# Softmax denominators of differential attention, both maps summed on VectorE

## The diff under test

VectorE now adds all 1024 columns of P into one accumulator at each step of part B; item L, its products with ones and the VectorE additions of its bank are gone, so L2 comes at a fixed slot, four after the chunk's last step. The small transfers to DRAM and back (reciprocals, subnorm and norm factors) are issued on SyncE's queue in slots of their own instead of on GpSimd's, which waited for each in line. In a slot the single items now precede the job products. Two work tiles move into free parts of KA.

```diff
@@ make_plan
         for c in BCH:
             r = s - 64 * c
-            if 4 <= r <= 64 and r % 4 == 0:
-                specials.append(Item("L", (c, r // 4 - 1), 1, s))
-        l15 = [...]
-        for c in l15:
-            it = Item("L2", c, 1, s)
-            plan.at[("L2", c)] = it
-            specials.append(it)
+            if r == 68:
+                specials.append(Item("L2", c, 1, s))
@@ build_slots
         elif kind == "L2":
             dve[e + 2].append(("RL", it))
-            pool[e + 3].append(("RL", it))
+            sp[e + 3].append(("LW", it))
+            sp[e + 6].append(("LR", it))
             dve[e + 10].append(("DD", it))
         elif kind == "MS":
             act[e + 2].append(("MS", it))
             pool[e + 3].append(("MS", it))
+            sp[e + 4].append(("MW", it))
+            sp[e + 7].append(("MR", it))
...
+            sp[e + 4].append(("RW", it))
+            sp[e + 6].append(("RB", it))
@@ att_tensor (the loop over PLAN.jobs[s] now stands behind that over PLAN.single[s])
-            if it.kind == "L":
-                c, q = it.key
-                n0 = 64 * c + 4 * q
-                p.wait_ge(f.a_p, n0 + 4)
-                for i in range(4):
-                    ins = p.e.matmul(out[32 * i:32 * i + 32, :], lhsT=g.ones_b[:, 0:32], rhs=f.P[(n0 + i) % RP][:, 512:1024], start=True, stop=True)
-                ins.then_inc(f.p_l, 1)
...
             elif it.kind == "L2":
+                acc = f.acc[(it.n - 1) % 2]
                 p.wait_ge(f.v_acc, 64 * it.n)
-                p.wait_ge(f.v_l, 16 * it.n)
-                for i in range(4):
-                    p.e.matmul(out[:, i:i + 1], lhsT=f.acc1[it.n % 2][:, i * 128:(i + 1) * 128], rhs=g.ones_f[:, 0:1], start=True, stop=True)
-                    ins = p.e.matmul(out[:, 4 + i:5 + i], lhsT=f.acc2[it.n % 2][:, i * 128:(i + 1) * 128], rhs=g.r32_f[:, 0:1], start=True, stop=True)
+                for i in range(8):
+                    ins = p.e.matmul(out[:, i:i + 1], lhsT=acc[:, i * 128:(i + 1) * 128], rhs=g.ones_f[:, 0:1], start=True, stop=True)
@@ att_scalar (before an exponential overwrites a tile P)
                 a.wait_ge(f.v_acc, b_count(old))
-                a.wait_ge(f.p_l, PLAN.at[("L", (old // 64, old % 64 // 4))].n)
@@ att_vector
                 v.wait_ge(f.v_acc, nb - 1)
-                v.e.tensor_tensor(out=acc[:], in0=acc[:], in1=P[:, 0:512], op=ALU.add).then_inc(f.v_acc, 1)
+                v.e.tensor_tensor(out=acc[:], in0=acc[:], in1=P[:], op=ALU.add).then_inc(f.v_acc, 1)
...
-            elif what == "L":
-                c, q = it.key
-                acc = f.acc2[(it.n + 15) // 16 % 2]
-                v.wait_ge(f.p_l, it.n)
...
-                    v.e.tensor_tensor(out=acc[:], in0=acc[:], in1=B, op=ALU.add).then_inc(f.v_l, 1)
@@ att_pool (MS and RR likewise)
-            elif what == "RL":
-                pool.wait_ge(f.v_rl, i.n)
-                pool.e.dma_start(out=g.l_scr.ap()[i.n - 1], in_=g.w.rl[:]).then_inc(g.w.d_trip, 16)
-                g.w.trips += 1
-                pool.wait_ge(g.w.d_trip, 16 * g.w.trips)
...
```

More of the change, by code:

```diff
@@ L90, in consts_vector @@
     v.e.memset(g.ones_f[:], 1.0)
-    v.e.memset(g.r32_f[:], 1.0 / 32)
-    v.e.memset(g.ones_b[:], 1.0)
     v.e.memset(g.half_n[:], -0.5)
@@ L378 @@
 QAT = {KORD.index(t): i for i, t in enumerate(OWN) if i}
-HOLD = {"QA": 4, "QB": 4, "QT": 4, "G": 2, "KX": 2, "KY": 2, "VB": 2, "L": 2, "L2": 4, "MS": 4, "YA": 2, "YB": 2, "WO": 2, "NF": 4, "GT": 4, "UP": 2, "DN": 2, "NL": 4}
+HOLD = {"QA": 4, "QB": 4, "QT": 4, "G": 2, "KX": 2, "KY": 2, "VB": 2, "L2": 4, "MS": 4, "YA": 2, "YB": 2, "WO": 2, "NF": 4, "GT": 4, "UP": 2, "DN": 2, "NL": 4}
 def is_b(n):
@@ L520, in make_plan @@
             r = s - 64 * c
-            if 4 <= r <= 64 and r % 4 == 0:
-                specials.append(Item("L", (c, r // 4 - 1), 1, s))
-        l15 = [c for c in BCH if ("L", (c, 15)) in plan.at and ("L2", c) not in plan.at and plan.at[("L", (c, 15))].last is not None and plan.at[("L", (c, 15))].last + 4 <= s]
-        for c in l15:
-            it = Item("L2", c, 1, s)
-            plan.at[("L2", c)] = it
-            specials.append(it)
+            if r == 68:
+                specials.append(Item("L2", c, 1, s))
         for c in [c for c in BCH if ("L2", c) in plan.at and plan.at[("L2", c)].last is not None and plan.at[("L2", c)].last + 12 == s]:
@@ L623, in build_slots @@
         e = it.last
-        if kind in ("KX", "KY", "VB", "L"):
+        if kind in ("KX", "KY", "VB"):
             dve[e + 2].append((kind, it))
@@ L763, in wait_bank @@
         return
-    sem = {"QA": f.v_qa, "QB": f.v_qb, "QT": f.v_qt, "G": f.a_g, "KX": f.v_kx, "KY": f.v_ky, "VB": f.v_vb, "L": f.v_l, "L2": f.v_rl, "MS": f.a_ms, "YA": f.v_ya, "YB": f.v_yb,
+    sem = {"QA": f.v_qa, "QB": f.v_qb, "QT": f.v_qt, "G": f.a_g, "KX": f.v_kx, "KY": f.v_ky, "VB": f.v_vb, "L2": f.v_rl, "MS": f.a_ms, "YA": f.v_ya, "YB": f.v_yb,
            "WO": f.v_wo, "DN": f.v_dn, "NF": f.a_nf, "NL": f.a_nl, "GT": f.v_gt, "UP": f.v_up}[pr.kind]
@@ L769, in done_sem @@
 def done_sem(f, kind):
-    return {"QA": f.p_qa, "QB": f.p_qb, "QT": f.p_qt, "G": f.p_g, "KX": f.p_kx, "KY": f.p_ky, "VB": f.p_vb, "L": f.p_l, "L2": f.p_l2, "MS": f.p_ms, "YA": f.p_ya, "YB": f.p_yb,
+    return {"QA": f.p_qa, "QB": f.p_qb, "QT": f.p_qt, "G": f.p_g, "KX": f.p_kx, "KY": f.p_ky, "VB": f.p_vb, "L2": f.p_l2, "MS": f.p_ms, "YA": f.p_ya, "YB": f.p_yb,
             "WO": f.p_wo, "DN": f.p_dn, "NF": f.p_nf, "NL": f.p_nl, "GT": f.p_gt, "UP": f.p_up}[kind]
@@ L932, in att_tensor @@
                         ins.then_inc(f.p_h, 1)
[L933 to L938, removed]
         for it in PLAN.single[s]:
@@ L941, in att_tensor @@
             out = bank_ap(g, it.bank)
-            if it.kind == "L":
-                c, q = it.key
-                n0 = 64 * c + 4 * q
-                p.wait_ge(f.a_p, n0 + 4)
-                for i in range(4):
-                    ins = p.e.matmul(out[32 * i:32 * i + 32, :], lhsT=g.ones_b[:, 0:32], rhs=f.P[(n0 + i) % RP][:, 512:1024], start=True, stop=True)
-                ins.then_inc(f.p_l, 1)
-            elif it.kind == "QT":
+            if it.kind == "QT":
                 p.wait_ge(f.v_qp, it.n)
@@ L969, in att_tensor @@
                     ins = p.e.matmul(out[:, i:i + 1], lhsT=g.w.ss[:, i * 128:(i + 1) * 128], rhs=g.ones_f[:, 0:1], start=True, stop=True)
+                ins.then_inc(done_sem(f, it.kind), 1)
+        for it, m in PLAN.jobs[s]:
+            job_waits(g, f, p, it, m)
+            lhsT, rhs = job_operands(g, f, it, m, slice(0, 128))
+            ins = p.e.matmul(bank_ap(g, it.bank), lhsT=lhsT, rhs=rhs, start=(m == 0), stop=(m == it.nmm - 1))
+            if m == it.nmm - 1:
                 ins.then_inc(done_sem(f, it.kind), 1)
@@ L1039, in att_vector @@
             nb = b_count(n)
-            acc = f.acc1[(nb - 1) // 64 % 2 ^ 1]
+            acc = f.acc[(nb - 1) // 64 % 2]
             P = f.P[n % RP]
@@ L1044, in att_vector @@
                 v.wait_ge(f.p_l2, (nb - 1) // 64 - 1)
-                v.e.tensor_copy(acc[:], P[:, 0:512]).then_inc(f.v_acc, 1)
+                v.e.tensor_copy(acc[:], P[:]).then_inc(f.v_acc, 1)
             else:
                 v.wait_ge(f.v_acc, nb - 1)
-                v.e.tensor_tensor(out=acc[:], in0=acc[:], in1=P[:, 0:512], op=ALU.add).then_inc(f.v_acc, 1)
+                v.e.tensor_tensor(out=acc[:], in0=acc[:], in1=P[:], op=ALU.add).then_inc(f.v_acc, 1)
         c = s // 64 - 1
@@ L1192, in att_vector @@
                 v.wait_ge(w.d_g[i % 3], 16 * (i // 3 + 1))
-                v.e.tensor_tensor(out=w.ta[:], in0=B, in1=w.gt[i % 3][:, 0:512], op=ALU.mult).then_inc(f.v_ya, 1)
+                v.e.tensor_tensor(out=w.ta, in0=B, in1=w.gt[i % 3][:, 0:512], op=ALU.mult).then_inc(f.v_ya, 1)
             elif what == "YB":
@@ L1198, in att_vector @@
                 v.wait_ge(f.p_up, 22 * it.key[0])
-                v.e.tensor_tensor(out=w.tb[:], in0=B, in1=w.gt[i % 3][:, 512:1024], op=ALU.mult).then_inc(w.v_tb, 1)
+                v.e.tensor_tensor(out=w.tb, in0=B, in1=w.gt[i % 3][:, 512:1024], op=ALU.mult).then_inc(w.v_tb, 1)
                 v.wait_ge(f.v_ya, it.n)
                 v.wait_ge(w.v_tb, it.n)
-                v.e.tensor_tensor(out=w.yT[:, it.key[1], :], in0=w.ta[:], in1=w.tb[:], op=ALU.add).then_inc(f.v_yb, 1)
+                v.e.tensor_tensor(out=w.yT[:, it.key[1], :], in0=w.ta, in1=w.tb, op=ALU.add).then_inc(f.v_yb, 1)
             elif what in ("WO", "DN"):
@@ L1250, in att_pool @@
                 ins.then_inc(k.o_xb, 1)
-            elif what == "RL":
-                pool.wait_ge(f.v_rl, i.n)
-                pool.e.dma_start(out=g.l_scr.ap()[i.n - 1], in_=g.w.rl[:]).then_inc(g.w.d_trip, 16)
-                g.w.trips += 1
-                pool.wait_ge(g.w.d_trip, 16 * g.w.trips)
-                pool.wait_ge(f.v_dd, i.n - 1)
-                pool.wait_ge(f.v_fin, i.key)
```

(56 more changed lines are left out.)

## The program it belongs to

```python
def block(qi):
    sc = jnp.einsum('bhcqd,bhcsd->bhcqs', qi, k).astype(jnp.float32) * scale
    p = jax.nn.softmax(sc, axis=-1)              # two maps, c = 0 and 1
    diff = (p[:, :, 0] - lam * p[:, :, 1]).astype(v.dtype)
    return jnp.einsum('bhqs,bhse->bhqe', diff, v)
...
ob = rms_norm(ob, subln_b[l]) * (1.0 - lambda_init)
```

## Where the time went without the edit

| | before |
|---|---|
| median of 3 runs | 3281.84 us (3251.11 to 3295.29) |
| the profiled execution, its own time | 3251.74 us |
| its span (core 1, the slowest) | 3250.7 us |
| TensorE busy | 2917.1 us, 90% |
| VectorE busy | 1776.1 us, 55% |
| ScalarE busy | 2253.4 us, 69% |
| chain that ended last, by engine | TensorE 72%, VectorE 9%, issue 7%, ScalarE 6%, DMA 4% |
| products of P with ones (L947), 1024 | 103.8 us busy together |
| sum of the first map (L1048), 1008 | 694.9 us busy, 689 ns each |
| exponentials (L985), 2048 | 1979.8 us busy, 1028 ns each |

### Its profile

The page is one execution under the profiler, slowest core; times in us unless marked ns, Lnnn a source line. Parts: engine busy times, 40 slices in busy tenths (PEclk is TensorE's granted clock), DMA queues, the critical chain, the costliest instruction groups (busy, mean ns, idle before and its releaser), DMA issues.

```text
span 3250.7 us, 61653 instructions; the slowest of 8 cores (3227.2 to 3250.7 us)
## 1 busy us (share of the span) xinstructions
PE 2917.1 (90%) x19402; PEld 1147.0 (35%) x19402; DVE 1776.1 (55%) x2713; ACT 2253.4 (69%) x2602; POOL 391.2 (12%) x371
## 2 busy tenths in 40 slices
PE   4889888999999999889999889998889997899887
PEld 3672323333333333333333333333333332333333
DVE  5883334332222221046668877777877768775533
ACT  2568887888899999997778666676757765663111
POOL 3351110112322310000000000000000000000000
PEclk8769999999999999999999999999989999999988
DMA  6654232324434333043334433334533335233533
GB/s 185 192 190 122 64 102 69 98 68 109 116 93 124 87 81 75 3 140 94 98 93 131 119 80 110 101 113 132 146 90 110 109 113 170 79 101 101 172 108 123
DMA packets 162329, 358.36 MB, mean 110 GB/s; under 512 B 21728, under 2 KB 56864, under 8 KB 152736
## 3 DMA queue, kind: packets, MB, share of 16 engines
q1 hardware_dynamic: 152880, 308.66, 30.8%
q0 software_dynamic: 9136, 45.74, 7.7%
HBM read 343.16 MB, written 68.30 MB: 127 GB/s over the span
## 4 chain that ended last, share of the span: by engine, by line
PE 72%; DVE 9%; issue 7%; ACT 6%; DMA 4%; DVEq 0%; POOL 0%; ACTq 0%; SPq 0%; POOLq 0%
PE ps L936 29%; PE ps L903 12%; PE ps L902 9%; PE ps L887 8%; PE ps L886 6%; ACT P L985 5%; PE ps L947 2%; DVE acc L1048 2%; PE ps L188 1%; DMA xf<-x_T 1%; PE ps L195 1%; DMA rrn<-r_scr 1%; DVE acc L1165 1%; DMA r_scr<-rp 1%; PE ps L964 0%
## 5 line engine op out<-in xcount | busy, mean ns | idle before, releaser
L985 ACT ACTIVATE P<-ps 128x1024 bf16<-128x1024 f32 x2048 | 1979.8, 1028 | 494.9 <-PE ps L886 331.3
L1048 DVE TENSOR_TENSOR acc<-acc,P 128x512 f32<-128x512 f32 x1008 | 694.9, 689 | 213.5 <-ACT P L985 184.9
L902 PE MATMUL ps<-P,vb 64*128 64x512 bf16 x4096 | 622.6, 385 | 6.3 <-DVE o L1061 6.3
L903 PE MATMUL ps<-P,VA 64*128 64x512 bf16 x4096 | 618.7, 381 | 0.0
L887 PE MATMUL ps<-qc,KA 64*128 64x512 bf16 x2048 | 401.9, 386 | 67.4 <-ACT P L985 51.4
L936 PE MATMUL ps<-yT,W 128*128 128x512 bf16 x1664 | 413.9, 390 | 50.6 <-DVE acc L1165 21.9
L886 PE MATMUL ps<-qc,kb 64*128 64x512 bf16 x2048 | 401.7, 389 | 28.6 <-ACT P L985 22.4
L902 PEld LDWEIGHTS ps<-P,vb 64*128 64x128 bf16 x4096 | 207.8, 96 | 177.4 <-issue 25.1
L903 PEld LDWEIGHTS ps<-P,VA 64*128 64x128 bf16 x4096 | 209.5, 95 | 152.1 <-issue 15.3
L936 PEld LDWEIGHTS ps<-yT,W 128*128 128x128 bf16 x1664 | 147.8, 99 | 304.7 <-issue 169.2
L887 PEld LDWEIGHTS ps<-qc,KA 64*128 64x128 bf16 x2048 | 113.8, 93 | 396.8 <-issue 358.5
(11 more groups left out here) (176 smaller groups left out, 2354.2 us busy)
## 6 DMA issues: line engine op xcount, KB each, us to landing
W<-w_scr SPq DMA_DIRECT2D x352, 256.0 KB, 2.9
kb<-k_scr SPq DMA_DIRECT2D x128, 256.0 KB, 3.2
vb<-v_scr SPq DMA_DIRECT2D x128, 256.0 KB, 3.9
kxf<-x_T SPq DMA_DIRECT2D x14, 2048.0 KB, 11.6
w_scr<-w_all POOLq DMA_DIRECT2D x100, 256.0 KB, 4.4
xf<-x_T SPq DMA_DIRECT2D x16, 1024.0 KB, 10.0
oaT<-x_T SPq DMA_DIRECT2D x16, 1024.0 KB, 10.6
ktb<-tab_b SPq DMA_DIRECT2D x16, 512.0 KB, 4.1
```

The lines of the kernel that those rows point to most:

```text
L902: return p.e.matmul(out, lhsT=f.vb[i % 4][r, (kt % 8) * 128:(kt % 8 + 1) * 128], rhs=rhs, start=start, stop=stop)
L903: return p.e.matmul(out, lhsT=g.VA[r, kt, 64 * m:64 * m + 128], rhs=rhs, start=start, stop=stop)
L985: a.e.activation(out=f.P[n % RP][:], in_=g.PS[n % 2][:], func=AF.Exp, scale=0.125).then_inc(f.a_p, 1)
L1048: v.e.tensor_tensor(out=acc[:], in0=acc[:], in1=P[:, 0:512], op=ALU.add).then_inc(f.v_acc, 1)
```

## Timing with the edit

The edit cost 3.5% of the run time.

The changed kernel takes 3375.62 us (median of four runs, 3367.54 to 3384.14), against 3268.62 us for the kernel before in the same comparison (four runs, 3251.11 to 3295.29). The ratio is 1.0346, with a 95% interval of 1.0273 to 1.0419: slower, by about 107 us. In some executions the cores of one die run at a visibly lower granted clock and take some per cent longer; the ratios in this document leave such executions out.

What follows compares the result with a forecast made beforehand. VectorE was taken to bound part B at 1.55 to 1.66 us a step, costing 30 to 135 us over 1024 steps, against 10 to 20 us given back. About 80 us added to 3282 gave 3360 us, range 3280 to 3430.

Steps and rivals of the forecast that it cites:

- The limit passes from TensorE to VectorE: Part B: VectorE's work grows to 1223 us in a 1200 us stretch of 787 steps, so it becomes the limit.
- The one price that was borrowed from another line: VectorE's addition in part B: 1024 float columns cost about 1246 ns, where the addition took 689 ns.
- Relief of TensorE: Part B: products with ones go, 103.8 us at most; without VectorE the step would fall from 1.525 to about 1.42 us.
- the opposite case: Part B: addition only 1.15 us, wait hidden, VectorE at 1.46 us a step, about 3200 us; faster by over 2%: 0.12.
- The wait of an addition for the one before: VectorE in part B: each addition waits about 0.1 us for its predecessor's write, up to 100 us over 1024 steps.
- Unevenness: Part B: two to four other operations share one slot, VectorE cannot catch up and TensorE stands still; no separate size given.
- Giving back: Transfers on SyncE's queue and free banks may give back 10 to 20 us.

## Looking back

### Why the prediction was right, and which terms were off

The prediction was 3360 us, slower, within 3280 to 3430; the time was 3375.62 us against 3268.62 us. Direction and main mechanism held: VectorE becomes the limit in part B. Several terms of the sum were off, some against each other, and one cost, the clock's, was not in it.

**The main cause.** VectorE has no room for the second map's sum. With the wide addition it is busy 1441 of the 1585 us that fifteen chunks of part B take, where it was busy 1079 of 1445 us (a chunk is 64 steps, one head against all keys; slowest core each time); the addition went from 4.2% to 27.4% of the chain between 1700 and 2900 us. Shown by runs: with only the sum moved and all else as before, the kernel took 1.022 (1.0125 to 1.032) of the time before, and its eight cores 1559 to 1574 us for the fifteen chunks; with all but the sum changed, 1.0045 (0.9993 to 1.0096); with the addition cut to the first map and the products with ones still gone, 0.971 (0.960 to 0.981).

**The limit passes from TensorE to VectorE.** For the stretch from 1700 to 2900 us, forecast was a VectorE need of 1223 us for 787 steps, 1.554 us a step, ahead of waits. The trace has 1079.5 us for 704 steps, 1.533 us. The one price that was borrowed from another line, 1246 ns for an addition of 1024 columns, came out at 1222 ns; that is 25 us too much over 1024 steps, and by luck it hid a part of what other terms lacked. The Trainium skill, "VectorE: DVE Perf Modes", section "The TRN2 errata — SBUF-src ops pay a fixed extra latency per instruction", gives (N + 151) / 0.96 ns for a float addition of N columns. An estimate by it is 690.6 ns for 512 columns and 1224 ns for 1024. This case's 689 and 1222 ns agree, although one of the inputs is bf16 here.

**Relief of TensorE.** Forecast was a step of 1.42 us without the products, from 1.525, if VectorE had room. With the products gone and only the first map summed, the kernel goes through fifteen chunks at 1383.8 / 960 = 1.441 us a step, from 1445.1 / 960 = 1.505. That is 0.064 us, but these steps hold 87 job products more, and what follows them is 32 us shorter. From the first copy of part B to the end it is 93 us, or 0.09 us for each of 1024 steps, close to the forecast 0.10; a part of it may come from the 128 us less of work that VectorE has there. The relief did not matter for the sum, since VectorE set the pace; it would have for the opposite case.

**The wait of an addition for the one before.** Forecast was about 0.1 us. Between two additions with nothing between them the changed kernel leaves 1.33 - 1.22 = 0.11 us. With two accumulators in turn, so that an addition waits only for the one two steps back, the distance was 1.14 us, still at VectorE's pace, so the wait costs 0.19 us there: the gap and an overlap of 0.08 us that it forbids. Over a whole chunk it was worth 4 to 6.5 us in the first and the fifth chunk, 0.06 to 0.10 us a step.

**Unevenness, the term that had no price.** The forecast of 1.55 to 1.66 us a step named it without one. Over the fifteen chunks the steps took 1.651 us on the slowest core (1585.2 / 960) and 1.615 to 1.627 us on six others, within that. But the forecast was worked out for the stretch from 1700 to 2900 us, where the chunks have the most other work for VectorE, and there it was 1.705 us on the slowest core and 1.669 us on core 0 (719 steps), above it. On the slowest core VectorE idles 120.5 us of these 1200: 71.3 before additions, of which some 44 have no named releaser, as short gaps such as the wait for the predecessor have none; 18.1 for the subnorm factors from m_scr; 11.8 for the norm factors; 5.6 before the reciprocals. On core 0 it idles 92 us. So a VectorE that is nearly full still waits. The loss also depends on the chunk: the second, where its 89 us of work fit into the 97.4 us that the chunk had taken, did not get longer, and the fifth, with 101 us of work, went from 90 to 94 us up to 109.4 us.

**Giving back.** Forecast were 10 to 20 us from the free banks and the transfers on SyncE's queue together. The banks gave it: the last chunk and the tail shrank by 22 us, with 109 fewer job products behind the last step, and by the same 22 us with the sum alone moved. The transfers gave nothing: with all but the sum changed the kernel was at 1.0045 of before. In the changed kernel the subnorm factors took 6.3 us from issue to landing at the median, up from 4.2, in the kernel with all but the sum changed 4.8 us, and with the sum alone moved 5.1 us.

**What was not in the forecast: TensorE's clock.** Over the fifteen chunks the mean granted clock of the slowest core fell from 0.97 to 0.91 (full is 2.4 GHz, the lower level 1.2 GHz). Two things are in that number.

The first is on the slowest core and its neighbour, cores 3 and 2, alone. Between about 2240 and 2410 us they show 0.81 in stretches in which TensorE hardly stood still, as in this one of core 3 (busy us and instructions of PE, PEld, DVE, ACT and POOL, then granted clock and DMA); no other core of this execution, and no core in the profiled executions of the five other kernels, shows that level in part B.

```profile
2250.00:2290.00 40.00, 39.21 (x227) 13.45 (x227) 35.92 (x33) 28.33 (x32) 1.30 (x1) 0.81 0.46 108
```

In the tenth chunk of part B, with the same VectorE work on both, core 3 and core 0 of the changed kernel read:

```profile
2328.00:2449.10 121.10, 99.18 (x528) 34.51 (x524) 105.57 (x107) 68.04 (x77) 3.02 (x2) 0.77 0.39 96
```

```profile
2324.40:2436.30 111.90, 86.25 (x540) 32.29 (x545) 106.21 (x107) 70.40 (x80) 2.94 (x2) 0.92 0.30 85
```

VectorE is busy 106 us on both, but the core at 0.77 needs 9 us more for the chunk. Over the fifteen chunks cores 2 and 3 took 1583 and 1585 us and the six others 1551 to 1562 us, where all eight had taken 1434 to 1445 us before. In each of the four executions of the changed kernel one such pair ended last, at 3364 to 3383 us with a mean clock of 0.92, and the six others at 3320 to 3350 us with 0.925 to 0.94. So over 100 us of the stretch are there on every core, and the 16 to 37 us by which one pair ends behind the others go with a lower clock on that pair. Whether the change calls that forth is open.

The second is on all cores: while TensorE waits for VectorE, its clock falls to the lower level at times. In the fifth chunk of core 3 TensorE stood 6.9 us at once for a copy by VectorE, until 1788.3 us, and the granted clock from 1786 to 1798 us was 0.50; the chunk's mean was 0.88. In the fourth, TensorE was busy only 73% of the time, but no single wait was longer than 1.6 us, and the mean was 0.96. The Trainium skill, "TensorE: Matmul & The Clock Gate", section "What's actually happening", says that the gate follows how busy TensorE has recently been; the fall around the long wait fits that, and the fourth chunk shows that the mean busy share of a chunk does not tell it. How much of the 107 us comes through this is open: slower products also make waits, and no run held the clock fixed. In the first and the fourth chunk the clock was 0.95 or more and the chunks were still 5 and 12 to 15 us longer, so the clock is not the main cause.

### What to carry to other kernels

Before work is moved to an engine that "has half its time free", add up that engine's time in the stage where the work lands, per step, with the price of the new instruction and a tenth of a microsecond for each that must wait for its predecessor. Do it by parts of the stage, as the other work is uneven: here a part in which the sum stayed 8% below the old time lost nothing, and one in which it came out above lost more than the difference. If the sum comes to the step that the old limit set, the move loses; in this kernel VectorE still idled 92 to 120 of 1200 us while it set the pace. An engine at 75% in its stage can take some work, but not 0.38 us in a step of 1.5 us; whether half of the sum would fit was not tried. When several things are changed at once, a run with the one and a run with all the others settle which of them costs. And look at the other cores before a figure of the slowest one is put down to the change: here a wait of 18 us for a transfer was 4 to 7 us on six of them.

### What the runs showed of the hardware

- Additions of 128x1024 whose predecessor need not be finished start before it ends: ten of 1.22 us followed each other every 1.14 us; where each waited for the one ahead, every 1.33 us.
- Exponentials of 128x1024 overlap too: nine of 1.02 us each followed each other every 0.92 us where nothing held them.
- Products with 32 columns of ones, four side by side, were 103.8 us busy for 1024 of them; the kernel without them, which also has 128 us less of VectorE work, was 93 us shorter from the first addition on.
- Two cores of one die showed a granted clock of 0.81 for stretches with TensorE busy 39 of 40 us, while core 0 of the same die, busy 29 of the same 40 us, had 0.93.
- The same transfer of 256 KB, issued on SyncE's queue, landed after 6.3 us in the changed kernel and 4.8 us in the one with the sum put back; issued on GpSimd's, after 4.2 us before and 5.1 us with the sum alone moved (medians of 16 on one core). The other queue went with 0.6 and 1.2 us more, the moved sum with 0.9 and 1.5 us more.
